# Value projection of a hybrid decoder block: stationary rows, 128 moving columns

**Trace summary.** The page is one execution under the profiler, slowest core; times in us unless marked ns, Lnnn a source line. Parts: engine busy times, 40 slices in busy tenths (PEclk is TensorE's granted clock), DMA queues, the critical chain, the costliest instruction groups (busy, mean ns, idle before and its releaser), DMA issues.

```text
span 2281.1 us, 29046 instructions
## 1 busy us (share of the span) xinstructions
PE 2257.2 (99%) x10822; PEld 1832.9 (80%) x10822; DVE 1426.0 (63%) x2706; ACT 756.0 (33%) x1610; POOL 232.8 (10%) x186
## 2 busy tenths in 40 slices
PE   7999999999999999999999999999999999999998
PEld 6888888878888888888788788888877787788886
DVE  4767667764666665564557667665556657677752
ACT  4333332342333331032344344102135455441121
POOL 3544400100000000010000000001000000000010
PEclk9999999999999999999999999999999999999999
DMA  8877788798566665566755565556765555545555
GB/s 315 288 265 265 270 289 290 273 342 321 166 203 183 181 175 183 190 254 238 263 185 170 166 199 156 169 196 239 257 258 144 179 161 168 156 136 183 187 193 201
DMA packets 99339, 493.53 MB, mean 216 GB/s; under 512 B 15360, under 2 KB 18304, under 8 KB 54144
## 3 DMA queue, kind: packets, MB, share of 16 engines
q1 hardware_dynamic: 90464, 488.90, 63.8%
q10 hardware_dynamic: 8736, 2.78, 0.6%
HBM read 378.37 MB, written 113.27 MB: 216 GB/s over the span
## 4 chain that ended last, share of the span: by engine, by line
PE 96%; DVE 2%; DMA 1%; issue 1%; ACT 0%; SPq 0%; DVEq 0%; ACTq 0%
PE PJ L769 75%; PE SC L828 6%; PE SC L860 5%; PE TB L869 3%; PE OB L893 1%; PE OB L894 1%; PE OB L828 1%; PE PJ L828 1%; PE OB L896 1%; PE OB L895 1%; PE TB L904 0%; DMA Wraw<-w_stream 0%; DMA PX<-x_t 0%; PE TB L920 0%; PE SC L769 0%
## 5 line engine op out<-in xcount | busy, mean ns | idle before, releaser
L769 PE MATMUL PJ<-hT,Wp 128*128 128x512 f32 x6480 | 1571.4, 394 | 0.5 <-DVE PX L1632 0.5
L769 PEld LDWEIGHTS PJ<-hT,Wp 128*128 128x128 f32 x6480 | 1189.5, 188 | 254.0 <-issue 17.7
L1552 DVE SCALAR_TENSOR_TENSOR ACCS<-UA,col,ACCS 128x512 f32<-128x512 f32 x464 | 350.7, 798 | 0.4
L1066 ACT ACTIVATE PX<-SC,negm 128x512 f32<-128x512 f32 (+3 forms) x320 | 196.2, 623 | 145.5 <-DVE negm L1381 143.6
L1426 DVE TENSOR_TENSOR ZA<-TB,ZA 128x512 fp32r<-128x512 f32 (+1 forms) x144 | 95.1, 660 | 177.0 <-ACT ZA L1086 176.0
L1381 DVE TENSOR_REDUCE negm<-SC 128x2 f32<-128x1024 f32 (+3 forms) x160 | 169.0, 1061 | 40.3 <-PE SC L860 37.6
L1086 ACT ACTIVATE ZA<-TB 128x512 fp32r<-128x512 f32 (+1 forms) x144 | 82.6, 574 | 321.8 <-PE TB L869 321.8
L1137 ACT ACTIVATE TG<-PJ,col 128x512 f32<-128x512 f32 x64 | 44.1, 690 | 351.2 <-PE PJ L769 351.2
L1419 DVE SCALAR_TENSOR_TENSOR PX<-PX,sc 128x512 f32<-128x512 f32 (+3 forms) x160 | 108.0, 695 | 51.0 <-ACT PX L1077 50.8
L828 PE MATMUL SC<-Wp,KM 128*128 128x512 f32 x384 | 121.5, 389 | 0.0
L1077 ACT ACTIVATE PX<-PX,sc 128x512 f32<-128x512 f32 (+3 forms) x160 | 98.9, 655 | 64.9 <-DVE sc L1408 44.6
(11 more groups left out here) (192 smaller groups left out, 2037.4 us busy)
## 6 DMA issues: line engine op xcount, KB each, us to landing
Wp<-split_weights SPq DMA_DIRECT2D x264, 1024.0 KB, 4.8
split_weights<-Wp SPq DMA_DIRECT2D x88, 1024.0 KB, 4.9
Wraw<-w_stream SPq DMA_DIRECT2D x88, 512.0 KB, 5.9
KM<-keys SPq DMA_DIRECT2D x24, 512.0 KB, 5.9
VM<-values SPq DMA_DIRECT2D x24, 512.0 KB, 6.5
PX<-x SPq DMA_DIRECT2D x16, 512.0 KB, 7.6
out<-PX SPq DMA_DIRECT2D x16, 512.0 KB, 10.6
keys<-KM SPq DMA_DIRECT2D x12, 512.0 KB, 9.5
```

Source lines behind the costliest of these rows:

```text
L769: mm = pe.matmul(pj(c, r)[:, :], wt, rhs[:, 1 if q == 1 else 0, k, :], start=(n == 0), stop=(n == 3 * ktiles - 1))
L1066: a = act.activation(probs(c, h, t, j, m)[:, 0:w], SC[k][:, m, 0:w], ACT.Exp, bias=negm[:, t % 2, j, m:m + 1], accum_out=lsum[:, t % 2, j, ...
L1552: a = dve.scalar_tensor_tensor(out=acc, in0=src, scalar=col[:, n:n + 1], in1=acc, op0=ALU.mult, op1=ALU.add)
```

**Starting point.**

| | before |
|---|---|
| median of 3 runs | 2284.86 us (2284.36 to 2284.91) |
| profiled execution, span | 2281.1 us |
| TensorE matmuls (PE) | 2257.2 us busy, 99% of the span, 10822 instructions |
| TensorE weight loads (PEld) | 1832.9 us busy, 80% |
| VectorE (DVE) | 1426.0 us busy, 63% |
| ScalarE (ACT) | 756.0 us busy, 33% |
| PE's share of the chain that ended last | 96% |

**Task.**

```python
SEQ, D_MODEL, N_DIFF_HEADS = 2048, 1024, 4
h = rmsnorm(x, norm_g[l])
proj = h @ w_in[l]
(a_val, a_gate, a_z, q, k, v, b_z,
 c_b, c_c, c_x, c_z, gates) = jnp.split(proj, SPLIT_IDX, axis=-1)
vh = v.reshape(b, s, N_DIFF_HEADS, 128)
...
p = jax.nn.softmax(scores, axis=-1)
a = p[:, :, 0] - lam * p[:, :, 1]
o = jnp.einsum("bhqk,bkhe->bqhe", a, vh)
```

**Modification.** The 24 matmuls of a value group become 96: the stationary operand is a 128x128 block of the transposed input `hT` (its columns are rows of x), and the moving operand is the 128x128 block of weights, for each of four blocks of rows. The result has rows on partitions. The four turns per head and chunk and their place in the order of `TB` go. ScalarE and VectorE read `VT` in SBUF where they read `TB`, and a semaphore of its own (`v_lo`) tells when the low part is written.

```diff
--- before.py
+++ after.py
@@ -214,7 +214,6 @@
 Q_LO_AT = 3
 K_LO_AT = 1
 Z_AT = 1
-VTURN_AT = 42
 VHI_AT = 43
 VLO_AT = 44
 ZCHI_AT = 69
@@ -402,9 +401,6 @@
     order = {}
     for c in range(NCHUNK):
         for p in range(SPAN):
-            for h in range(H):
-                if p == HEAD_STEPS * h + VTURN_AT:
-                    order["v", c, h] = len(order)
             for h, q, j, g in turned_at(c, p):
                 order["u", c, h, q, j, g] = len(order)
             for h, q in pairs_at(c, p - OSUM_LAG[c]):
@@ -514,7 +510,7 @@
         pj_free = [sem("pj_free0"), sem("pj_free1")]
         tanh_done = sem("tanh_done")
 
-        qk_hi, v_turned, v_hi = sem("qk_hi"), sem("v_turned"), sem("v_hi")
+        qk_hi, v_lo, v_hi = sem("qk_hi"), sem("v_lo"), sem("v_hi")
         masked = sem("masked")
         qk_done, sc_free = sem("qk_done"), [sem("sc_free0"), sem("sc_free1")]
         negm_ready, wdiff_ready, wexp_done = sem("negm_ready"), sem("wdiff_ready"), sem("wexp_done")
@@ -671,7 +667,7 @@
                              KM[:, :, c * CHUNK:(c + 1) * CHUNK].bitcast(F32)).then_inc(k_stored, 16)
 
             def store_values(c, h):
-                sp.wait_ge(tb_free, TURN["v", c, h] + 1)
+                sp.wait_ge(v_lo, head_at(c, h) + 1)
                 sp.dma_start(vd[h, :, NT * c:NT * (c + 1), :],
                              VM[:, NT * c:NT * (c + 1), :].bitcast(F32)).then_inc(v_stored, 16)
 
@@ -788,12 +784,26 @@
                         pe.wait_ge(h_lo, k + 1)
                     project(0, r, r, KT, hT, 3 * k + q, 3 * k + q + 1)
 
+            def project_rows(c, r, i, lo, hi):
+                slot = weight_slot(c, i)
+                for n in range(lo, hi):
+                    k, q = divmod(n, 3)
+                    wt = Wp[:, slot, 1 if q == 2 else 0, k * P:(k + 1) * P]
+                    for b in range(NT):
+                        mm = pe.matmul(pj(c, r)[:, b * P:(b + 1) * P], hT[:, 1 if q == 1 else 0, k, b * P:(b + 1) * P],
+                                       wt, start=(n == 0 and b == 0), stop=(n == 3 * KT - 1 and b == NT - 1))
+                if hi == 3 * KT:
+                    mm.then_inc(group_done, 1)
+
             def row_part(c, r, i, part):
 
                 if part == 0:
                     weight_ready(c, i)
                     free_bank(c, r)
-                project(c, r, i, KT, hT, 4 * part, 4 * part + 4)
+                if r < G_GA and r % HEAD_TILES == V_:
+                    project_rows(c, r, i, 4 * part, 4 * part + 4)
+                else:
+                    project(c, r, i, KT, hT, 4 * part, 4 * part + 4)
 
             def y_part(c, m, g, i, part, off):
                 r = y_group(m, g)
@@ -881,7 +891,7 @@
                     if h == 0 and q == 0:
                         wait(pe, fin_freed, 8 * c)
                     if q == 0:
-                        pe.wait_ge(tb_free, TURN["v", c, h] + 1)
+                        pe.wait_ge(v_lo, head_at(c, h) + 1)
                 if q == 0 and g == 0 and j < c:
                     pe.wait_ge(v_loaded[j], 16 * (loads_before(c, h, j) + 1))
                 whole = j < c or len(turned_blocks(c, q, j, g)) == 4
@@ -912,14 +922,6 @@
                     mm = pe.transpose(TB[:, i * P:(i + 1) * P], ost[:, 5, i:i + 1].to_broadcast([P, P]), identf[:, :])
                 mm.then_inc(o_spread, 1)
 
-            def turn_values(c, h):
-                r = head_group(h, V_)
-                pe.wait_ge(pj_free[bank(r)], bank_use(c, r) + 1)
-                wait(pe, tb_free, TURN["v", c, h])
-                for b in range(NT):
-                    mm = pe.transpose(TB[:, b * P:(b + 1) * P], VT[:, b * P:(b + 1) * P], identf[:, :])
-                mm.then_inc(v_turned, 1)
-
             def ln_means(c):
                 pe.wait_ge(ln_sum, c + 1)
                 pe.wait_ge(tb_free, LAST_O[c] + 1)
@@ -943,9 +945,6 @@
                 if c > 0:
                     pe.wait_ge(h_lo, KT * (c + 1))
                 for p in range(SPAN):
-                    for h in range(H):
-                        if p == HEAD_STEPS * h + VTURN_AT:
-                            turn_values(c, h)
                     for u in units_of(c, p, 0):
                         scores(c, *u)
                     for u in turned_at(c, p):
@@ -1020,13 +1019,14 @@
                 act.activation(KM[:, 0, c * CHUNK:(c + 1) * CHUNK], pj(c, r)[:, :], ACT.Copy).then_inc(qk_hi, 1)
 
             def value_hi(c, h):
-                act.wait_ge(v_turned, head_at(c, h) + 1)
+                r = head_group(h, V_)
+                act.wait_ge(pj_free[bank(r)], bank_use(c, r) + 1)
                 wait(act, pv_done, turned(c, h, 0, 0, 0))
                 if h == 0:
                     wait(act, fin_done, FIN_SIGNALS * c)
                 elif c < NCHUNK - 1:
                     act.wait_ge(v_stored, 16 * head_at(c, h))
-                act.activation(VM[:, NT * c:NT * (c + 1), 0:P], TB[:, :].rearrange("p (b n) -> p b n", n=P),
+                act.activation(VM[:, NT * c:NT * (c + 1), 0:P], VT.rearrange("p (b n) -> p b n", n=P),
                                ACT.Copy).then_inc(v_hi, 1)
 
             def tanh_tile(c, h, idx):
@@ -1483,8 +1483,8 @@
 
             def value_lo(c, h):
                 dve.wait_ge(v_hi, head_at(c, h) + 1)
-                dve.tensor_tensor(VM[:, NT * c:NT * (c + 1), P:2 * P], TB[:, :].rearrange("p (b n) -> p b n", n=P),
-                                  VM[:, NT * c:NT * (c + 1), 0:P].bitcast(F32), ALU.subtract).then_inc(tb_free, 1)
+                dve.tensor_tensor(VM[:, NT * c:NT * (c + 1), P:2 * P], VT.rearrange("p (b n) -> p b n", n=P),
+                                  VM[:, NT * c:NT * (c + 1), 0:P].bitcast(F32), ALU.subtract).then_inc(v_lo, 1)
 
             def tile(c, h, idx):
                 r = head_group(h, idx)
@@ -1516,7 +1516,7 @@
                     dve.tensor_copy(CT[:, :], src[:, :]).then_inc(pj_free[b], 1)
                     dve.wait_ge(pj_free[b], use + 1)
                 elif idx == CX:
-                    dve.wait_ge(v_turned, head_at(c, h) + 1)
+                    dve.wait_ge(v_lo, head_at(c, h) + 1)
                     dve.tensor_copy(V2[:, 0:HALO_C], haloC[:, h, :])
                     dve.tensor_tensor(V2[:, HALO_C:], CT[:, :], src[:, :], ALU.mult).then_inc(pj_free[b], 1)
                     dve.wait_ge(pj_free[b], use + 1)
```

**Outcome.** Change in run time: +3.4%.

The changed kernel takes 2362.49 us, the median of 4 runs (2361.38 to 2363.34), against 2284.61 us for the kernel before: 77.9 us slower, a ratio of 1.0342 with a 95% interval of 1.033 to 1.0354. The granted TensorE clock is 0.999 of full in both profiles, so the clock has no part in the difference.

The account below looks back on a forecast made before the run. The prediction took TensorE to bound the kernel, busy 99% of the span. Narrow matmuls would add 93 us over 16 groups; less the turns' 5.8 us, that made +87 us: 2372 us, range 2345 to 2398.

Parts of the forecast that it names:

- TensorE bounds the kernel: Whole kernel: TensorE's matmuls are busy 2257.2 us, 99% of the span, so changes to its stream land nearly in full.
- The turns give back 5.8 us: Value groups: removing four turns saves 0.36 us in each of 16 groups, 5.8 us in all.
- A pair of a load and 128 columns takes 0.118 us: Value groups: 96 load-paced pairs at about 0.118 us take 11.3 us a group, 5.8 us more than before.
- The term was forecast at 93 us: Value-group matmuls: 5.8 us more for each group, 93 us more over 16 groups, before subtracting the turns.
- The way to the other side: Value groups: loads hide wholly under 128 columns, 0.06 us a pair; only the turns' 5.8 us are saved, about 2280 us.
- That the load sets the pace: Value-group matmuls: a stream of load and 128-column pairs goes at the load's pace, about 0.118 us a pair.
- narrow moving operands are slow: Value-group matmuls, rival in the experiments: narrow moving operands are slow in themselves, 0.111 us per 128 columns; no chance given.
- each instruction has a fixed cost: Value-group matmuls, rival in the experiments: every matmul instruction has a fixed cost, 0.111 us; no chance given.
- load and stream come in turn: Value-group matmuls, rival in the experiments: load and stream stand one behind the other, half of 0.111 us each; no chance given.

**Why the prediction was right.**

The main cause: each of the 96 matmuls of a value group brings a load of 128 stationary columns, which takes about 0.11 us at full clock, and 128 moving columns stream too briefly to hide it. 96 such pairs take 10.67 us where 24 matmuls of 512 columns took 5.48. What shows it: with 64 stationary columns in each load, and the same 1536 loads and matmuls of 128 moving columns, a group took 5.76 us and the kernel 2283.9 us, 78.6 us less than the changed one. (That edit also writes only 64 of the 128 output partitions. They are not the limit: the matmuls of 512 columns write all 128 and stream at 0.228 us, 0.057 per 128 columns.)

Point by point:

- **TensorE bounds the kernel, so its change lands in full: right.** The time grew by 77.9 us and the matmuls' busy time by 77.6 us. VectorE's busy time moved by 3.9 us and ScalarE's by 1.2, off the path but for short waits: TensorE waited for VectorE for 14.3 us in the profile before and 17.0 in the one after.
- **The turns give back 5.8 us: right in kind, a little small.** With the turns out and the projection left as it was, the kernel took 2276.4 us, 7.4 us less than before, with an interval of 4.8 to 10.7. The prediction took the distance between starts, 0.36 us for four turns; the chain of waits of the kernel before gives them 0.44 us, 7.0 us for 16 groups. The difference is in the first wide matmul behind the turns: it starts early, and the next starts 0.31 us after it (58.65 to 58.96) in place of 0.23. Both figures lie in the interval, and TensorE's busy time fell by the 7.0.
- **A pair of a load and 128 columns takes 0.118 us: right, a little large.** It takes 0.111 us (96 in 10.67 us). The figure was read from a half of the distance over a 128-wide and a 256-wide product, 0.23 us for both. That half is 0.115; the prediction called it about 0.12 and went on with 0.118, for which it has no row, and these 0.003 us are 5 us over 1536 pairs. The 0.115 itself was a mixture: with 256 moving columns in each of the 96 a pair takes 0.120 us, with 128 it takes 0.111. The term was forecast at 93 us; 16 groups at 5.19 us are 83.0 us. The pairs were put 10 us too high and the turns 1.2 us too low, both to the same side, which makes 11 us; the 2 us that the measured terms leave open (below) bring it to the 9.5 between 2372 and 2362.5.
- **A closer row lay in the kernel before.** The turns that the change removes are themselves pairs of a load of 128 stationary and 128 moving columns, and four of them took 0.44 us of the chain, 0.110 each. Their operands are fp32 and not fp32r, and their load records are shorter (138 ns in the median against 188), so the row is a hint and not a proof. With 0.110 in the same sum (96 x 0.110 less 5.48, 16 times, less 7.0) the estimate would have been 2359 us, 3 us from what was measured.
- **The way to the other side, loads that hide wholly under 128 columns, 0.06 us a pair and 2280 us: it did not happen.** The pair takes 0.111 us. That way stood on one start 0.06 us after a 128-wide product. The load of that next product had begun at the same time as the 128-wide one (67.63 us), and the price came one matmul later, 0.17 us for 256 columns. A single distance beside a narrow matmul doesn't price it; the distance over several does.
- **That the load sets the pace** was an inference in the prediction, and the runs bear it out against three rivals: that narrow moving operands are slow, that each instruction has a fixed cost, and that load and stream come in turn. Half the stationary columns bring a pair to 0.060 us, which neither slow narrow operands nor a fixed cost allow. Twice the moving columns bring it only to 0.120 us, and half of them, while the clock was at full, to 0.108. Load and stream in turn, each half of the 0.111, would give 0.167 and 0.083. Unequal parts in turn, 0.102 and 0.009, would fit these figures to within 0.002, but 512 columns, which have such a load each, would then take 0.138 us, and they take 0.228.

The Trainium skill, "TensorE: Matmul & The Clock Gate", section "LDWEIGHTS (loading the stationary operand)", puts a load at its columns over 1.2 in ns, whatever the number of rows, which makes 107 ns for 128 columns. This case agrees in the distance between pairs: 108 to 111 ns where the load sets the pace; no run here varies the rows alone. The same page's section "Back-to-back issue gap" gives about 81 ns for each matmul of 128 columns in a stream of loads and matmuls; here it is 111 ns for fp32r, and the measurement decides. By its 81 ns a group would take 7.8 us, an estimate from that page, and the sum would come out about 37 us above the kernel before, less 7 for the turns: 30 us, well under half of what was measured.

What isn't shown: about 2 us of the 77.9 are in no term above (83.0 less 7.0 is 76.0). The 83.0 takes one group for all 16, which alone can be off by that much: TensorE's busy time puts the same step at 84.6 us. The four executions of the changed kernel also differ by 2 us among themselves (2361.38 to 2363.34), so no cause can be named for so small a rest.

**What to carry to other kernels.**

Swapping the operands of a projection to get its output the right way round keeps the multiplications and can multiply the loads. Here each load of 128 stationary columns needed about 0.11 us, and 512 moving columns (0.228 us) hid it where 128 did not, so it cost 83 us to save 7 us of turns. Before such a swap count the pairs, and price one by the larger of its load and its stream (here 0.003 to 0.006 us more than that: 0.060 against 0.057 and 0.120 against 0.114), read from the distance over a run of several instructions or from the chain of waits.

**What the runs showed of the hardware that was not expected.**

TensorE's granted clock can fall in a stretch where its records leave no gap. With 64 moving columns to each load of 128 stationary ones, the engine ran 0.108 us a pair, and in the first group, after some 4 us of them, the granted clock was 0.50 (1.2 GHz), where a pair took 0.213 us: the pace of the loads halved with the clock. The clock fell so in each of the 16 groups, 2.8 to 8.2 us after the group's first matmul. It was back near full (0.98) only in the window from 64 us, some 5 us after the next group's 512-wide matmuls had begun at 58.95, and those took 0.44 us each at half clock. The kernel took 2493.0 us, 130 us more than with 128 moving columns, though it multiplied less. With 128 moving columns the clock held at 1.00 through the whole group. So a matmul that does less work between the same loads made the kernel slower, and only the granted clock of the windows showed why: the busy share stood at 99% in both. Less work in a matmul does not do it by itself: with 128 moving columns and 64 stationary ones, as many multiplications, the granted clock was 0.998 over the kernel. What in the pairs makes the clock fall, no run here shows.
